# A hybrid decoder step on one core: order of the sample states, of two exponentials and of the last output projection

## What was changed

The samples' inputs to the states (`sample_x`) move on VectorE ahead of the second chunk's diagonal, and the rounds of `new_states` follow with other work between them; they no longer wait for the copy of the prompt's last state, whose transposes go to banks 0 and 1 instead of 6 and 7. SyncE loads unit 2 second, issues both halves of the states' stores before unit 0, and unit 1's load comes after unit 4's and waits for the second half's stores by a semaphore of its own. GpSimd's and ScalarE's batch 5 of the decays comes earlier, on ScalarE ahead of a SiLU. The two halves of the last projection (tile 1) run interleaved, half 0 four matmuls ahead, in one order of weight rows. The sample gate's semaphore is another one.

```diff
 (SyncE)
-                                 state[:, b].rearrange("p g j n -> p g (j n)")).then_inc(sem("ssm_s_out"), 16)
+                                 state[:, b].rearrange("p g j n -> p g (j n)")).then_inc(sem("states_late" if half else "ssm_s_out"), 16)
...
-            for n in [3, 0, 4, 2, 1, 5, 6, 7] + list(range(UNITS, TURN_UNITS)):
+            for n in [3, 2, 0, 4, 1, 5, 6, 7] + list(range(UNITS, TURN_UNITS)):
                 if n == 0:
                     store_states(0)
+                    store_states(1)
                     sp.wait_ge(sem("ssm_s_out"), 16 * 4)
                 elif n == 2:
                     sp.wait_ge(sem("y_sums"), 9)
                     sp.wait_ge(sem("fin_out"), 16)
                 elif n == 1:
-                    store_states(1)
-                    sp.wait_ge(sem("ssm_s_out"), 16 * 8)
+                    sp.wait_ge(sem("states_late"), 16 * 6)
 (GpSimd)
             decayed_x(0)
+            decays_in(5)
             pool.wait_ge(sem("Xd_ready"), 1)
-            pool.wait_ge(sem("leA_ready"), 4)
+            pool.wait_ge(sem("leA_ready"), 6)
...
             pool.wait_ge(sem("seg_ps"), 1)
-            decays_in(5)
             decays_in(6)
...
-            nc.gpsimd.tensor_tensor(y[0:NS, 2, :], y[0:NS, 2, :], z[0:NS, 2, :], ALU.mult).then_inc(sem("yz_ready"), 1)
+            nc.gpsimd.tensor_tensor(y[0:NS, 2, :], y[0:NS, 2, :], z[0:NS, 2, :], ALU.mult).then_inc(sem("Bm_ready"), 1)
 (ScalarE)
             chunk_decays(1)
+            decay_weights(5)
             gate_silu(0)
-            decay_weights(5)
             gather_old_rows()
             gate_silu(2)
             chunk_sums(0, 1)
...
-            nc.scalar.activation(d3(fin_nat, 512), ps[:, 6:8, :], ACT.Copy).then_inc(sem("read_act"), 1)
+            nc.scalar.activation(d3(fin_nat, 512), ps[:, 0:2, :], ACT.Copy).then_inc(sem("read_act"), 1)
 (VectorE)
             weights(8)
+            sample_x()
+            add_diagonal(1)
+            gated(1, 3)
             mix_scales([(4, 6)], 2)
             scale_tile(2)
-            add_diagonal(1)
-            gated(1, 3)
             last_state()
-            sample_x()
             mixT_evac(2, 0)
+            new_states(0)
             mix_scales([(2, 4)], 3)
             scale_tile(1)
+            new_states(1)
             add_mixed(0, 0)
-            for turn in range(3):
-                new_states(turn)
+            new_states(2)
+            new_states(3)
             mixT_evac(1, 0)
             add_mixed(0, 1)
-            new_states(3)
             mixT_evac(1, 2)
 (TensorE)
 def new_states(turn):
                     pe.wait_ge(sem("yd_out"), 3)
-                    pe.wait_ge(sem("read_act"), 1)
+                    pe.wait_ge(sem("St_ready"), 2)
...
 def last_state():
                 pe.wait_ge(sem("St_ready"), 2)
+                wait_mixT(pe, 0, 2)
+                wait_mixT(pe, 2, 0)
                 for j in range(8):
-                    last = nc.tensor.transpose(ps[:, 6 + j // 4, (j % 4) * P:(j % 4 + 1) * P], St[:, j * P:(j + 1) * P], ident)
+                    last = nc.tensor.transpose(ps[:, j // 4, (j % 4) * P:(j % 4 + 1) * P], St[:, j * P:(j + 1) * P], ident)
...
-            mixed(0, 1, natural, {1: sample_rows, 2: last_state, 4: lambda: new_states(0), 7: lambda: new_states(1), 10: lambda: new_states(2)})
+            mixed(0, 1, natural, {1: sample_rows, 3: lambda: new_states(0), 5: last_state, 6: lambda: new_states(1), 9: lambda: new_states(2), 11: lambda: new_states(3)})
             before_1()
             mix_turn(1, 1)
-            new_states(3)
...
-            mixed(1, 0, natural, {1: first_router, 3: lambda: router_sum(0, 0), 5: sample_turn, 7: sample_router, 9: lambda: router_sum(2, 1), 11: lambda: prefix(0, 0)})
...
-            mixed(1, 1, leaving, {2: lambda: prefix(2, 1), 9: half_routed, 11: half_scored})
+            def mixed_last(lead, between):
+
+                order = [(0, i) for i in range(lead)]
+                for i in range(12 - lead):
+                    order += [(1, i), (0, lead + i)]
+                order += [(1, i) for i in range(12 - lead, 12)]
+                for at, (half, i) in enumerate(order):
+                    if at in between:
+                        between[at]()
+                    k = leaving[i]
+                    last = nc.tensor.matmul(ps[:, h_bank(1, half), :], mixT[:, k, cols(1)], w_rows(k)[:, 512 * half:512 * half + 512], start=(i == 0), stop=(i == 11))
+                    if half and i % 2 == 1:
+                        last.then_inc(sem("expert_slot_used"), 1)
+                    elif half == 0 and i == 11:
+                        last.then_inc(sem("wo_ps"), 1)
+
+            mixed_last(4, {1: first_router, 3: lambda: router_sum(0, 0), 5: sample_turn, 7: sample_router, 9: lambda: router_sum(2, 1), 11: lambda: prefix(0, 0),
+                           14: lambda: prefix(2, 1), 22: half_routed})
             gather_tile(2, 1, (0,))
+            half_scored()
             pe.wait_ge(sem("h_mixed"), 5)
```

More of the change, by code:

```diff
@@ L812, in _ @@
             pool.wait_ge(sem("fin_out"), 16)
-            pool.wait_ge(sem("ssm_s_out"), 16 * 8)
+            pool.wait_ge(sem("ssm_s_out"), 16 * 4)
+            pool.wait_ge(sem("states_late"), 16 * 6)
         @block.scalar
@@ L882, in chunk_sums @@
             def chunk_sums(c, turn):
-                act.wait_ge(sem("yz_ready"), turn)
+                if c == 2:
+                    act.wait_ge(sem("Bm_ready"), 3)
+                else:
+                    act.wait_ge(sem("yz_ready"), turn)
                 for g in range(G):
@@ L1021, in _ @@
             decay_weights(8)
-            chunk_sums(2, 2)
+            chunk_sums(2, None)
             act.wait_ge(sem("y_sums"), 7)
             nc.scalar.activation(dts[:, 4:6], stat[:, 4:6], ACT.Sqrt, bias=stat[:, 60:61]).then_inc(sem("mix_rt"), 1)
-            chunk_sums(1, 3)
+            chunk_sums(1, 2)
             act.wait_ge(sem("y_sums"), 9)
@@ L2194, in before_1 @@
                 pe.wait_ge(sem("mix_ready"), 4)
+                pe.wait_ge(sem("read_act"), 1)
                 mix_turn(1, 0)
-            mixed(0, 1, natural, {1: sample_rows, 2: last_state, 4: lambda: new_states(0), 7: lambda: new_states(1), 10: lambda: new_states(2)})
+            mixed(0, 1, natural, {1: sample_rows, 3: lambda: new_states(0), 5: last_state, 6: lambda: new_states(1), 9: lambda: new_states(2), 11: lambda: new_states(3)})
             before_1()
             mix_turn(1, 1)
-            new_states(3)
             pe.wait_ge(sem("h_mixed"), 1)
```

## The program it belongs to

```python
D_MODEL = 1024; SEQ = 256; DEC_BATCH = 8; DEC_SEQ = 4; SSD_CHUNK = 128; N_EXPERTS = 32; TOP_K = 4

def ssd_chunked(xh, dt, A, Bg, Cg, init_state, chunk):
...
    y_diag = jnp.einsum('bcgels,bcsgep->bclgep', CB[:, :, :, None] * Lmat, X)      # within a chunk
    states = jnp.einsum('bclgn,bclgep->bcgepn', Bc, X * decay_states[..., None])
    states = jnp.concatenate([init_state.reshape(b, G, E, P, N)[:, None], states], axis=1)
...
    new_states = jnp.einsum('bgezc,bcgepn->bzgepn', decay_chunk, states)
    prev_states, final = new_states[:, :-1], new_states[:, -1]                     # final is an output

def ssd_branch(...):
    y, final = ssd_chunked(xh, dt, A, Bg, Cg, init_state.astype(f32), chunk)
    y = y.reshape(b, L, SSD_INNER) * jax.nn.silu(z.astype(f32))
    yg = y.reshape(b, L, SSD_GROUPS, SSD_INNER // SSD_GROUPS)
    yg = yg * lax.rsqrt(jnp.mean(yg * yg, axis=-1, keepdims=True) + NORM_EPS)

def token_mixer(...):
...
    y = jnp.concatenate([y_ssd, o], axis=-1) @ w_out

h = h + token_mixer(rmsnorm(h)); h = h + moe_ffn(rmsnorm(h), router, 32 experts' w1, b1, w2, b2)
```

## Where the time went without the edit

| | |
|---|---|
| time, median of 3 runs | 1242.67 us (1242.38 to 1243.07) |
| the profiled execution's own time | 1238.47 us |
| span in the profile | 1236.6 us |
| TensorE (PE) busy | 1198.7 us, 97% |
| VectorE (DVE) busy | 364.1 us, 29% |
| ScalarE (ACT) busy | 238.3 us, 19% |
| granted TensorE clock | 1.00 |
| DMA | 463.56 MB, mean 375 GB/s |
| chain that ended last, by engine | PE 76%, DMA 19%, DVE 2%, ACT 1% |

### Profiler output for the unedited kernel

The page is one execution under the profiler, slowest core; times in us unless marked ns, Lnnn a source line. Parts: engine busy times, 40 slices in busy tenths (PEclk is TensorE's granted clock), DMA queues, the critical chain, the costliest instruction groups (busy, mean ns, idle before and its releaser), DMA issues.

```text
span 1236.6 us, 14748 instructions
## 1 busy us (share of the span) xinstructions
PE 1198.7 (97%) x5832; PEld 523.7 (42%) x5832; DVE 364.1 (29%) x746; ACT 238.3 (19%) x485; POOL 51.5 (4%) x45
## 2 busy tenths in 40 slices
PE   9999999899999999999999999999999999999997
PEld 6777666434333333333433333333333333333332
DVE  2467326784412120302212121303122221212122
ACT  2013433624111201110111202011111111110103
POOL 0000033421000000000000000000000000000000
PEclk9999999999999999999999999999999999999999
DMA  9677666269999999999999999999999999999995
GB/s 292 206 257 251 201 220 263 84 228 368 417 408 430 427 427 428 429 428 428 428 429 429 428 428 428 428 428 428 429 428 428 428 428 428 429 427 430 427 429 235
DMA packets 64367, 463.56 MB, mean 375 GB/s; under 512 B 7704, under 2 KB 25268, under 8 KB 38380
## 3 DMA queue, kind: packets, MB, share of 16 engines
q1 hardware_dynamic: 62206, 459.02, 90.4%
q10 hardware_dynamic: 1582, 2.22, 0.5%
q0 software_dynamic: 544, 1.84, 0.4%
HBM read 455.82 MB, written 7.24 MB: 374 GB/s over the span
## 4 chain that ended last, share of the span: by engine, by line
PE 76%; DMA 19%; DVE 2%; ACT 1%; issue 1%; POOL 0%; SPq 0%; DVEq 0%; ACTq 0%; POOLq 0%
PE ps L2344 28%; DMA ring<-in_w 19%; PE ps L2368 12%; PE ps L1847 10%; PE ps L2279 5%; PE ps L2131 3%; PE ps L2271 2%; PE ps L2263 2%; PE ps L2265 1%; PE ps L2330 1%; PE ps L2352 1%; PE ps L1890 1%; DVE ring L1459 1%; PE ps L2287 1%; PE ps L1866 1%
## 5 line engine op out<-in xcount | busy, mean ns | idle before, releaser
L2344 PE MATMUL ps<-ring,own 128*64 128x512 f32 x1456 | 324.3, 593 | 7.7 <-DMA ring<-in_w 7.7
L2344 PEld LDWEIGHTS ps<-ring,own 128*64 128x64 f32 x1456 | 110.7, 137 | 200.7 <-issue 177.9
L1706 DVE TENSOR_SCALAR own<-ps 128x512 f32<-128x512 f32 x32 | 22.1, 691 | 527.4 <-PE ps L2344 527.4
L2368 PE MATMUL ps<-ring,own 128*64 128x512 f32 x592 | 133.5, 595 | 5.4 <-issue 5.2
L2344 PE MATMUL ps<-own 128*64 128x512 f32 x592 | 133.9, 593 | 3.0 <-DMA own<-in_w 3.0
L1847 PE MATMUL ps<-own,ring 128*128 128x288 f32 x512 | 129.8, 408 | 0.0
L1847 PEld LDWEIGHTS ps<-own,ring 128*128 128x128 f32 x512 | 95.1, 190 | 28.5 <-issue 4.1
L2368 PE MATMUL ps<-own 128*64 128x512 f32 x432 | 98.4, 595 | 3.5 <-issue 2.6
L2279 PE MATMUL ps<-own 128*128 128x512 f32 x180 | 88.5, 617 | 0.0
L2368 PEld LDWEIGHTS ps<-ring,own 128*64 128x64 f32 x592 | 44.2, 137 | 84.4 <-issue 75.7
L2344 PEld LDWEIGHTS ps<-own 128*64 128x64 f32 x592 | 44.6, 137 | 83.3 <-issue 80.0
(11 more groups left out here) (372 smaller groups left out, 962.5 us busy)
## 6 DMA issues: line engine op xcount, KB each, us to landing
ring<-in_w SPq DMA_DIRECT2D x128, 2048.0 KB, 32.2
own<-in_w SPq DMA_DIRECT2D x63, 2048.0 KB, 30.7
ring<-in_w_in SPq DMA_DIRECT2D x16, 1024.0 KB, 7.7
ring<-in_cache_win_k SPq DMA_DIRECT2D x8, 1024.0 KB, 5.5
ring<-in_cache_win_v SPq DMA_DIRECT2D x8, 1024.0 KB, 5.4
ring<-in_w_out SPq DMA_DIRECT2D x6, 1024.0 KB, 11.0
ring<-in_state_ssm SPq DMA_DIRECT2D x8, 512.0 KB, 7.4
out_ssm_sample<-ring SPq DMA_DIRECT2D x8, 512.0 KB, 12.5
```

Source lines behind the costliest of these rows:

```text
L1706: nc.vector.tensor_scalar(xg_o, hid[:, 0], LIMIT, None, ALU.min).then_inc(sem("glu_ready"), 1)
L2344: last = nc.tensor.matmul(ps[C * half:C * half + C, 1 + m, :], xT[:, k, C * u:C * u + C], rows[:, D * half + 512 * m:D * half + 512 * m + ...
L2368: last = nc.tensor.matmul(ps[C * half:C * half + C, 4, :], gT[:, (k % 4) * P + C * (k // 4):(k % 4) * P + C * (k // 4) + C], rows[:, 512 * ...
```

## On the chip

The edit hardly moved the run time (-0.48%).

| | before | after |
|---|---|---|
| first comparison: median | 1242.87 us (6 runs, 1239.86 to 1245.01) | 1236.99 us (6 runs, 1235.48 to 1238.42) |
| ratio of the two, 95% interval | | 0.9952 (0.9937 to 0.9967) |
| second comparison, other session: median | 1240.76 us (23 runs, 1237.72 to 1244.51) | 1237.51 us (12 runs, 1235.93 to 1240.12) |
| ratio, 95% interval | | 0.9977 (0.9964 to 0.9989) |
| profiled execution: its time, span | 1238.47 us, 1236.6 us | 1237.42 us, 1235.6 us |

The kernel is faster: by 5.9 us in the first comparison and by 3.3 us in medians (2.9 us by the ratio) in the second, which has more runs. The two profiled executions differ by only 1.0 us in span, and that is the first thing to explain.

What follows compares the result with a forecast made beforehand. The stream of the experts' weights through DMA sets the end, which only an earlier first expert matmul moves, by as much as itself. 1.7 us from table loads plus 0.2 us from the states gave 1240.7 us, range 1238.8 to 1242.8.

Steps and rivals of the forecast that it cites:

- main mechanism: On ScalarE around batch 5, one table load of 1.28 us instead of three; 1.7 of 2.56 us saved counts.
- two table loads fewer on ScalarE: Batch 5's exponential ahead of both SiLUs saves 2.56 us, of which 1.7 us goes down the chain through the second chunk.
- the later first SiLU: On ScalarE the first SiLU, now after the exponential, ends some 0.7 us later, and the next sums wait for its product.
- Loading ahead would not move the end: Earlier loads of the first units only fill them before the experts; only an earlier first expert matmul moves the end.
- The states' order: Rounds of new states start about 1.8 us earlier, but TensorE reaches the samples' projection only 0.2 us sooner.
- The interleaved halves, priced at nothing: In the last projection the two interleaved halves hold the same matmuls; no term in the sum.
- The feared stall behind the second stores: Unit 0's load behind the second stores; if TensorE stalls a further 4.5 us, end at 1245.3 us; slower, chance 0.08.
- the sum: Gain up to the first expert matmul: 1.7 us from table loads plus 0.2 us from the states, 1.9 us, giving 1240.7 us.
- The chance of 0.54: Whole kernel's time stays within 0.2% of before, chance 0.54, against 0.38 faster and 0.08 slower.

## Review

### Why the prediction missed the time although its main mechanism held

The prediction was 1240.7 us, within 1238.8 to 1242.8 us; the changed kernel's median was 1236.99 us, 5.9 us under the 1242.87 us of before. In a second comparison, with 12 and 23 runs, the difference of the medians was 3.3 us. Several numbers below are at an equal clock: over 136 runs of the kernel before, the changed kernel and kernels with parts of the change, the time rises by 0.93 us (plus or minus 0.10) for each 0.001 by which TensorE's mean granted clock falls, and by that slope every kernel's time is brought to a clock of 1.000.

**The main cause of the gain: two table loads fewer on ScalarE.** The prediction said that with batch 5's exponential ahead of both SiLUs one table load of 1.28 us is left of three, and that 1.7 us of the 2.56 us saved reaches the path. This held, and was slightly too small: from the attention matmuls ahead of it to the third SiLU the chain takes 17.38 us instead of 19.31, 1.93 us less, in every kernel that has batch 5's new place and in none that has not. With batch 5 alone moved the kernel was faster by 0.16% (2.0 us, interval 0.9971 to 0.9997; 1.4 us at an equal clock, plus or minus 0.7). With batch 5 alone put back into the changed kernel the ratio to before was 0.9996 (0.9984 to 1.0009), so no gain shows without it. As to the size, the first SiLU did start 0.65 us later against the attention matmuls (12.07 us after them, 11.42 before), as foreseen, but the row sums behind the second SiLU start 2.41 us earlier: of the 2.56 us, 0.15 us goes in a short wait for TensorE between the two SiLUs. Another 0.46 us goes as ScalarE's copy of the first chunk's state waits for the matmuls that make it; the third SiLU follows that copy. The prediction had taken 0.86 us off the saving for the later first SiLU; what cuts it short is TensorE's work there, by 0.61 us. No run moved GpSimd's product or ScalarE's exponential by itself, so that the gain is that of the loads rests on this timeline, whose parts add up to the 1.93 us within 0.02 us. The Trainium skill, "ScalarE: Activation LUTs", section "What ACT_TABLE_LOAD costs", has about 1283 ns for the load and about 1380 ns for a drain, 2.66 us a switch. The trace agrees on the load (1.28 us) and shows no such drain here: the load starts 0.01 to 0.02 us after the instruction ahead of it ends, and the next instruction 0.01 to 0.02 us after the load. By the page's figure two switches would be an estimated 5.3 us; the measured path gained 1.93 us.

**Loading ahead would not move the end: nothing in the runs against it.** The prediction said that units loaded earlier only fill the memory before the experts begin. After the change DMA's share is 0.03 at 315 to 320 us, 1.02 before. With the supply alone changed (SyncE's order and the interleaved halves) the ratio was 0.9985 (0.9968 to 1.0003), and at an equal clock 0.1 us apart from before, plus or minus 0.7. With batch 5 and the states changed and the supply left alone the kernel stands at 1235.6 us at an equal clock, as the whole change does in the second comparison.

**The states' order was worth 0.2 us: wrong in sign.** The first round does start 1.8 us earlier. But from the `diagonal` matmuls of decay batch 7 to the samples' projection it is 32.55 us (241.76 to 274.31) instead of 32.30 (241.79 to 274.09), 0.25 us longer: the last evacuation (0.61 us on VectorE) and the transposes that wait for it (0.63 us on TensorE, which the prediction's count does not name) now follow the fourth round instead of lying within the rounds. The interleaved halves, priced at nothing, give 0.2 us back (74.67 against 74.87 us from batch 7's `diagonal` to the first expert matmul with the supply alone changed). Together they are 0.01 us. So the path gained 1.94 us against the 1.9 us forecast, and that closeness is partly luck: the table loads gave 0.23 us more than the 1.7 us counted, the rest 0.2 us less. The feared stall behind the second stores didn't come.

**The step that failed: the sum was taken off a median of three, 1242.67 us, as if the clock cost nothing or the same in every run, with a range of 2 us to each side.** The rows came from an execution whose granted clock was 1.00 up to its last 2 us, 1238.47 us long, and the 1.9 us read from it was right for the path. The base of 1242.67 us is 4.2 us longer, and the prediction has no term for that. The later runs of the same kernel spread over 1237.7 to 1245.2 us, 7.5 us, with mean clocks of 0.992 to 1.000. What the runs show in place of that term: the 5.8 us between the means of the first comparison are 2.6 us that the change gives at an equal clock, 1.3 us because the six runs of the changed kernel had a mean clock of 0.9980 where the 58 later runs of before had 0.9966, and 1.9 us by which the six runs of before (mean 1242.8 us) lay above these 58 (1240.9 us). For those six no clock is on record, so whether that last part is clock too is not shown. Even taken off the 1240.9 us the sum would have given 1239.0 us, 2.0 us above the 1236.99 us measured. In both comparisons together the change gives 2.2 to 2.6 us at an equal clock (plus or minus 0.7 and 0.9), a little over the 1.94 us seen on the path. The chance of 0.54 for a change within 0.2% leaned on the same base; the second comparison (0.9977, interval 0.9964 to 0.9989) leaves open on which side of that bound the kernel is.

**Left open.** The changed kernel's mean clock was 0.9980 and 0.9976 against 0.9964 and 0.9969. The kernels with parts of the change show no order in it (0.9968 with batch 5, 0.9981 with the supply, 0.9969 with supply and states). So whether the change takes away some loss of clock isn't shown. With batch 5 alone the gain at an equal clock was 1.4 us, with any other part beside it 2.1 to 2.6 us; the difference is about as large as its interval, so whether the other parts add something isn't shown either. The stretch from the first expert matmul to the end varies from 917.98 to 919.94 us without a clear tie to a part; its 1.0 us between the two profiled executions, 918.98 and 919.94, is within that scatter.

### What to carry to other kernels

Before a difference of some microseconds is read from two traces or taken off a median, look at the granted clock of both executions and at the spread of the runs: here the spread of 7.5 us was three times the effect. What is lost or gained ahead of the experts' first matmul showed at the end: over the eight profiled executions that matmul starts within 6.8 us of itself (314.63 to 321.46 us), while the stretch behind it keeps to 2.0 us. In the order of ScalarE's work, count the switches between functions of different tables on the chain, and move an exponential beside its like where the engine feeding it can be early too; then look for the engine that ScalarE meets next, as its work sets how much of the saving arrives.

### What the runs showed of the hardware

TensorE's granted clock fell to the lower of its two levels (0.50, 1.2 of 2.4 GHz) in the mixer of six of the eight profiled executions, in three places that recur: at 11 to 18 us, at 161 to 167 us and at 231 to 242 us, each in three executions; one execution has all three falls, two have none. Most lasted 3 to 4 us and cost 1.1 to 1.7 us where one can be read alone; one lasted 6 to 7 us, and what followed was 2.95 us late. Ahead of the one at 161 us TensorE had been busy without a gap for the 5 us shown (5.00 of 5.00 us, clock 1.00), and full clock came back with the same work going on. Ahead of the one at 233 us in the kernel with the supply alone changed it had gaps (busy for 1.16 of the 2 us from 230 us). The profiled execution of the kernel before has such gaps too (busy for 1.12 of the 2 us from 231 us) and no fall. The Trainium skill, "TensorE: Matmul & The Clock Gate", section "Part 1: The HAM clock gate", has the engine's clock follow how busy it has been, with 1.2 GHz as the level of an idle one. The level agrees with the 0.50 here, and behind TensorE's last matmul the clock fell too, in all eight executions (0.50 over the last 2 us in five of them). Idleness ahead of it does not show in the busy time at 161 us, so what set that fall off stays open.
